# Ten xbc products and the qx products from seven part products, with the weight sums of xbc on GpSimd

## The edit

In each layer of the first block, xbc chunks 2 to 11 are made from seven part products; their weight sums are made by GpSimd (`weights_by_pool`) with a semaphore of its own, the token sums and the joins by VectorE, and the joined pair goes straight into the buffer that the convolution reads. ScalarE then starts the convolution from that buffer rather than from PSUM. In each layer of the second block, qx chunks 1 to 3 are made in the same way, with the weight sums by VectorE. One half product of `branch_s` (`beside`) also moves ahead of the wait for `base_loaded` and the four transposes `turn`.

```diff
-PER1 = {"silu_ready": 2 * KF, ...
+BY_SEVEN = tuple(range(2, 12))
+PER1 = {"opened": 1 + len(BY_SEVEN), "silu_ready": 2 * KF, ...
...
         product(X, 0, lambda g: a(0, g), "B11", first, False)
         product(X, 1, lambda g: a(1, g), "B21", False, False)
-        e.wait_ge(sems.sum_by_dve, 4 * f + 4)
+        if f in BY_POOL:
+            e.wait_ge(sems.sum_by_pool, 4 * SUMMED[f] + 4)
+        else:
+            e.wait_ge(sems.sum_by_dve, 4 * SUMMED[f] + 4)
         product(Y, 2, lambda g: s(4, g), "B22", first, False)
...
-        spec += many(L, "xbc", 1, "dve") + many(L, "xbc", 11, "act", 1) + many(L, "z_s", 8, "dve") + ...
+        for i in range(12):
+            spec += [((L, "xbc_7", (BY_SEVEN.index(i), b)), "dve") for b in range(2)] if i in BY_SEVEN else many(L, "xbc", 1, "act" if i else "dve", i)
...
-        spec += many(L, "qx", 1, "dve") + many(L, "qx", 3, "act", 1) + both(L, "xo_out", PAIRS)
+        spec += both(L, "qx", X_HEADS) + both(L, "xo_out", PAIRS)
...
+def weights_by_pool(g, seven, ring, f):
+
+    e, sems, c = g.e, g.sems, FAST[f]
+    w = ring[:, c % RING, :].rearrange("p (i n) -> p i n", i=4)
+    s = seven.s[:, f % 2]
+    e.wait_ge(sems.w_loaded[c % RING], 16 * loads(c))
+    if f >= 2:
+
+        e.wait_ge(sems.w_used, FAST[f - 2] + 1)
+    e.tensor_tensor(s[:, 0, :], w[:, 2, :], w[:, 3, :], ALU.add).then_inc(sems.sum_by_pool, 1)
+    e.tensor_tensor(s[:, 2, :], w[:, 0, :], w[:, 2, :], ALU.subtract).then_inc(sems.sum_by_pool, 1)
+    e.wait_ge(sems.sum_by_pool, 4 * SUMMED[f] + 1)
+    e.tensor_tensor(s[:, 1, :], s[:, 0, :], w[:, 0, :], ALU.subtract).then_inc(sems.sum_by_pool, 1)
+    e.wait_ge(sems.sum_by_pool, 4 * SUMMED[f] + 3)
+    e.tensor_tensor(s[:, 3, :], w[:, 1, :], s[:, 1, :], ALU.subtract).then_inc(sems.sum_by_pool, 1)
...
     def conv_in(n):
...
-        if n == 0:
-
-            e.wait_ge(sems.bulk_read_dve, BULK.read(L, name, i))
-            for t in range(2):
-                ins = e.activation(dst[:, t, :], m.pad[:, 0, t, 3:3 + S], ACT.Identity, scale=col("xbc_w", 4 * t + 3),
+        if n == 0 or name == "xbc" and i in BY_SEVEN:
+
+            if n:
+                nth = BY_SEVEN.index(i)
+                part_by_act(a, m.seven_xbc, L, "xbc_7", nth)
+                e.wait_ge(sems.bulk_read_dve, BULK.read(L, "xbc_7", (nth, 1)))
+            else:
+                e.wait_ge(sems.bulk_read_dve, BULK.read(L, name, i))
+            for kk in range(2):
+                t = 2 * n + kk
+                ins = e.activation(dst[:, t, :], m.pad[:, n % 2, kk, 3:3 + S], ACT.Identity, scale=col("xbc_w", 4 * t + 3),
                                    bias=col("xbc_b", t))
             ins.then_inc(sems.opened, 1)
...
     pair_opened_by_dve(v, m, L, "xbc", m.pad[:, 0, :, 3:3 + S])
+    tokens_by_dve(v, m, m.seven_xbc, 3 * L + 1, TOKENS_FROM[L, "xbc_7"])
...
     for n in range(12):
+        if n in BY_SEVEN:
+            join(v, m.seven_xbc, L, "xbc_7", BY_SEVEN.index(n), in_place=True)
+            if ROWS_AT <= n < ROWS_AT + 8:
+                rows(n - ROWS_AT)
         conv(n)
-        if ROWS_AT <= n < ROWS_AT + 8:
+        if ROWS_AT <= n < ROWS_AT + 8 and n not in BY_SEVEN:
             rows(n - ROWS_AT)
...
-def first_pool(g, m, L, cst):
+def first_pool(g, m, L, cst, ring):
...
     feed_by_pool(g, m, L, "ffn1")
+    for i in range(len(BY_SEVEN)):
+        weights_by_pool(g, m.seven_xbc, ring, FAST_FROM[L, "xbc_7"] + i)
...
     for i in range(1, 12):
-        if i > 1:
+        if i in BY_SEVEN:
+            t.by_seven(L, "xbc_7", (BY_SEVEN.index(i),), m.seven_xbc, 3 * L + 1, opens=False)
+        elif i > 1:
             t.product((L, "xbc", i), xT)
...
     for i in range(4, 8):
         kv_rows(i)
+    beside()
     e.wait_ge(sems.base_loaded, 16 * BLOCKS * (L + 1))
     for q in range(4):
         turn(LEVELS[0] - 1, q)
-    beside()
...
-    for i in range(1, 4):
-        e.wait_ge(sems.bulk_done, BULK.filled(L, "qx", i))
-        b = bk[BULK.bank(L, "qx", i)]
-        e.activation(m.qx[:, 2 * i:2 * i + 2, :], pair(b), ACT.Copy).then_inc(sems.bulk_read_act, 1)
+    for i in range(1, X_HEADS):
+        part_by_act(a, m.seven, L, "qx", i)
...
+    weights_by_dve(v, m.seven, ring, FAST_FROM[L, "qx"] + 1)
     norm_by_dve(v, m, 3 * L + 2, cols("xattn_norm", 8))
-    pair_opened_by_dve(v, m, L, "qx", m.qx[:, 0:2, :])
+    tokens_by_dve(v, m, m.seven, 3 * L + 2, TOKENS_FROM[L, "qx"])
+    opened_by_dve(v, m, L, "qx", m.qx[:, 0, :], m.qx[:, 1, :])
+    for i in range(1, X_HEADS):
+        if i + 1 < X_HEADS:
+            weights_by_dve(v, m.seven, ring, FAST_FROM[L, "qx"] + i + 1)
+        join(v, m.seven, L, "qx", i, in_place=True, to=m.qx[:, 2 * i:2 * i + 2, :])
...
-    bank = t.open_bulk(L, "qx", 0)
-    t.opening((bank[:, 0:S], bank[:, S:2 * S]), (False, True), 3 * L + 2)
-    for i in range(1, 4):
-        t.product((L, "qx", i), xT, 3 * L + 2 if i == 1 else None)
+    t.by_seven(L, "qx", X_HEADS, m.seven, 3 * L + 2)
     for hd in range(X_HEADS):
         bank = t.open_chain(L, "xs", hd)
-        if hd:
-            e.wait_ge(sems.bulk_read_act, BULK.read(L, "qx", hd))
-        else:
-            e.wait_ge(sems.bulk_read_dve, BULK.read(L, "qx", 0))
+        e.wait_ge(sems.bulk_read_dve, BULK.read(L, "qx", (hd, 1)))
```

More of the change, by code:

```diff
@@ L226, in __init__ @@
         self.sum_by_dve = sem("sum_by_dve")
+        self.sum_by_pool = sem("sum_by_pool")
         self.tx_by_dve = sem("tx_by_dve")
@@ L239, in clear @@
         self.nc.all_engine_barrier()
-PER1 = {"silu_ready": 2 * KF, "conv_done": 24, "features_ready": 12, "qkv_tanh": 12, "qkv_ready": 12, "z_tanh": 8, "gates_ready": 7, "base_solved": 1, "zd_gated": 4,
+BY_SEVEN = tuple(range(2, 12))
+PER1 = {"opened": 1 + len(BY_SEVEN), "silu_ready": 2 * KF, "conv_done": 24, "features_ready": 12, "qkv_tanh": 12, "qkv_ready": 12, "z_tanh": 8, "gates_ready": 7, "base_solved": 1, "zd_gated": 4,
         "y_summed": 4, "small_by_dve": 4, "small_by_act": 5, "dt_ready": 1, "split_ready": 1,
@@ L428, in opening, with by_seven @@
                 ins.then_inc(sems.bulk_done, 1)
-    def by_seven(self, L, name, n, sums, norm=None, by_token=False):
+    def by_seven(self, L, name, n, sums, norm=None, by_token=False, opens=True):
         e, sems = self.e, self.sems
@@ L440, in ready @@
                 e.wait_ge(sems.tx_by_dve, TOKENS_FROM[L, name] + made[what])
-        for i in range(n):
+        for i in range(n) if isinstance(n, int) else n:
             X, Y = self.open_bulk(L, name, (i, 0)), self.open_bulk(L, name, (i, 1))
-            if norm is not None and i < OPENING[norm]:
+            if opens and norm is not None and i < OPENING[norm]:
                 self.opening((X[:, 0:S], Y[:, 0:S]), (True, True), norm, i > 0)
@@ L448, in by_seven @@
                 continue
-            new = norm is not None and i == OPENING[norm]
+            new = norm is not None and i == (OPENING[norm] if opens else 0)
             self.seven(sums, FAST_FROM[L, name] + i, range(GROUPS), X, Y, lambda what, g: where[what](g), True, True,
@@ L552, in bulk_jobs @@
         spec += both(L, "ffn1", KF) + both(L, "down1", PAIRS)
-        spec += many(L, "xbc", 1, "dve") + many(L, "xbc", 11, "act", 1) + many(L, "z_s", 8, "dve") + many(L, "qkv", 12, "act") + both(L, "z_d", 4) + both(L, "gate_s", 3)
+        for i in range(12):
+            spec += [((L, "xbc_7", (BY_SEVEN.index(i), b)), "dve") for b in range(2)] if i in BY_SEVEN else many(L, "xbc", 1, "act" if i else "dve", i)
+        spec += many(L, "z_s", 8, "dve") + many(L, "qkv", 12, "act") + both(L, "z_d", 4) + both(L, "gate_s", 3)
         spec += many(L, "branch_s", 4, "dve") + many(L, "gate_d", 4, "act") + many(L, "gate_s", 1, "act", 3) + many(L, "branch_s", 4, "dve", 4)
@@ L638, in multiply_fast @@
     FAST_FROM[L, name] = len(FAST) - opening
-    FAST.extend(range(at + opening, at + chunks))
+    FAST.extend(range(at + opening, at + chunks) if isinstance(chunks, int) else [at + i for i in chunks])
     PARTS_FROM[L, name], state[0] = state[0] - opening, state[0] + parts - opening
@@ L647 @@
     multiply_fast(_L, "down1", _L * CHUNKS1 + KF, KF // 2, PAIRS, False)
+    multiply_fast(_L, "xbc_7", _L * CHUNKS1 + 33, BY_SEVEN, len(BY_SEVEN), True)
     multiply_fast(_L, "z_d", _L * CHUNKS1 + 65, 4, 4, True)
@@ L663 @@
     multiply_fast(_L, "mix_out", _at + CHUNKS2 - 33 - 3 * PAIRS, PAIRS, PAIRS, True, opening=1)
+    multiply_fast(_L, "qx", _at + CHUNKS2 - 33 - 2 * PAIRS, X_HEADS, X_HEADS, True, opening=1)
     multiply_fast(_L, "xo_out", _at + CHUNKS2 - 33 - PAIRS, PAIRS, PAIRS, True, opening=1)
@@ L666 @@
     multiply_fast(_L, "down", _at + CHUNKS2 - KF // 2, KF // 2, PAIRS, False)
+BY_POOL = {FAST_FROM[_L, "xbc_7"] + _i for _L in range(DEPTH) for _i in range(len(BY_SEVEN))}
+SUMMED = [sum((_g in BY_POOL) == (_f in BY_POOL) for _g in range(_f)) for _f in range(len(FAST))]
 def feed(L, name):
@@ L727, in __init__ @@
         assert sums_at + 6144 + 2 * (2 * S + P) <= self.at
```

(27 more changed lines are left out.)

## The program it belongs to

```python
def first_block(...):
    for l in range(DEPTH):
        h = h + 0.5 * swiglu(rms_norm(h, ffn1_norm[l]), ffn1_w_in[l], ffn1_w_out[l])
        u = rms_norm(h, mix_norm[l])
        (z_s, xbc, dt_s, qkv, z_d, b_d, a_d, gate_s, gate_d) = jnp.split(u @ w_in[l], split_points, axis=-1)
        y_s = mamba2_branch(z_s, xbc, dt_s, ...)    # xbc = silu(causal_depthwise_conv(xbc, conv_w, conv_b))
        y_d = deltanet_branch(qkv, z_d, b_d, a_d, ...)
        merged = (jax.nn.sigmoid(gate_s) * (y_s @ ssm_w_branch[l])
                  + jax.nn.sigmoid(gate_d) * (y_d @ dn_w_branch[l]))
        h = h + merged @ w_out[l]
        h = h + 0.5 * swiglu(rms_norm(h, ffn2_norm[l]), ffn2_w_in[l], ffn2_w_out[l])

def memory_cross_attention(h, mem_n, w_xq, w_xkv, w_xo):
    q = (h @ w_xq).reshape(bsz, seq, X_HEADS, X_HEAD_DIM)
    k, v = jnp.split(mem_n @ w_xkv, 2, axis=-1)
    s = jnp.einsum("bshd,bmhd->bhsm", q, k) * (X_HEAD_DIM ** -0.5)
    pr = jax.nn.softmax(s, axis=-1)
    o = jnp.einsum("bhsm,bmhd->bshd", pr, v).reshape(bsz, seq, D_MODEL)
    return o @ w_xo
```

## The kernel as it stood

| | us |
|---|---|
| median of 3 runs | 3310.29 (3309.13 to 3310.73) |
| time of the profiled execution | 3310.39 |
| its span in the profile | 3308.6 |
| TensorE busy (matmul) | 3268.2 (99%) |
| VectorE busy | 2231.6 (67%) |
| ScalarE busy | 651.5 (20%) |
| GpSimd busy | 232.0 (7%) |

### Its profile

How to read it: one execution, slowest core, us unless ns; L and a number is a source line. 1 busy time by engine, 2 the same in 40 slices (tenths; PEclk the granted TensorE clock), 3 DMA queues, 4 the chain that set the end, 5 groups by cost and what they waited for, 6 DMA issues and landing times.

```text
span 3308.6 us, 57002 instructions
## 1 busy us (share of the span) xinstructions
PE 3268.2 (99%) x24006; PEld 3068.3 (93%) x24006; DVE 2231.6 (67%) x5019; ACT 651.5 (20%) x1455; POOL 232.0 (7%) x308
## 2 busy tenths in 40 slices
PE   9999999999999999999999999999999999999998
PEld 8998888899999988888999999978999999888998
DVE  5645575477666445764676698875687798865785
ACT  1113233221111132331211101202211111212211
POOL 0200000000102000001001000200012000200031
PEclk9999999999999999999999999999999999999999
DMA  5443344244444433333444444344344444343443
GB/s 199 166 154 140 127 141 137 83 153 166 166 166 168 164 140 128 137 134 105 164 166 166 153 166 167 130 152 153 123 171 163 163 171 166 122 147 127 158 173 130
DMA packets 85408, 496.96 MB, mean 150 GB/s; under 512 B 20864, under 2 KB 25376, under 8 KB 26144
## 3 DMA queue, kind: packets, MB, share of 16 engines
q1 hardware_dynamic: 71840, 490.63, 42.4%
q10 hardware_dynamic: 13312, 2.67, 0.4%
HBM read 491.16 MB, written 2.11 MB: 149 GB/s over the span
## 4 chain that ended last, share of the span: by engine, by line
PE 89%; DVE 7%; ACT 1%; DMA 1%; issue 1%; ACTq 0%; SPq 0%; DVEq 0%
PE bank L336 81%; PE bank L1895 1%; DVE arena L969 1%; DVE arena L967 1%; DVE arena L971 1%; DVE arena L1431 1%; PE bank L491 1%; DVE arena L1679 1%; DVE arena L1682 1%; DVE arena L966 0%; PE bank L2626 0%; PE bank L2563 0%; PE bank L1967 0%; PE bank L1960 0%; PE bank L1871 0%
## 5 line engine op out<-in xcount | busy, mean ns | idle before, releaser
L336 PE MATMUL bank<-arena 128*128 128x128 f32 x8256 | 976.2, 275 | 2.4 <-DVE arena L971 2.3
L336 PEld LDWEIGHTS bank<-arena 128*128 128x128 f32 x8256 | 948.4, 192 | 3.2 <-DVE arena L971 3.2
L336 PE MATMUL bank<-arena,ring 128*128 128x128 f32 (+1 forms) x5952 | 941.3, 311 | 5.8 <-DMA ring<-w 5.8
L336 PE MATMUL bank<-xT,ring 128*128 128x128 f32 (+1 forms) x5696 | 939.3, 321 | 1.9 <-DVE arena L930 1.9
L336 PEld LDWEIGHTS bank<-arena,ring 128*128 128x128 f32 x5952 | 851.0, 192 | 68.2 <-issue 16.6
L336 PEld LDWEIGHTS bank<-xT,ring 128*128 128x128 f32 x5696 | 844.2, 191 | 66.0 <-DVE arena L930 2.6
L966 DVE TENSOR_TENSOR arena<-ring 128x512 f32<-128x512 f32 x312 | 215.3, 690 | 131.3 <-PE bank L336 112.8
L922 ACT ACTIVATE arena<-bank 128x128 f32<-128x128 f32 x270 | 75.1, 278 | 1042.7 <-PE bank L336 1037.3
L1003 DVE TENSOR_TENSOR arena<-arena,bank 128x256 f32<-128x256 f32 x270 | 112.9, 418 | 194.1 <-ACT arena L922 193.5
L971 DVE TENSOR_TENSOR arena<-ring,arena 128x512 f32<-128x512 f32 x312 | 219.0, 702 | 10.8
L967 DVE TENSOR_TENSOR arena<-ring 128x512 f32<-128x512 f32 x312 | 220.5, 707 | 0.0
(11 more groups left out here) (302 smaller groups left out, 2367.2 us busy)
## 6 DMA issues: line engine op xcount, KB each, us to landing
ring<-w SPq DMA_DIRECT2D x461, 1024.0 KB, 4.8
hT<-hT_d SPq DMA_DIRECT2D x4, 256.0 KB, 4.7
ring<-w SPq DMA_DIRECT2D x4, 256.0 KB, 5.3
arena<-blocks_d ACTq DMA_DIRECT2D x4, 256.0 KB, 5.4
arena<-memT_d SPq DMA_DIRECT2D x1, 1024.0 KB, 7.6
outT<-hT SPq DMA_DIRECT2D x4, 256.0 KB, 2.5
cst<-cst_d SPq DMA_DIRECT2D x1, 860.5 KB, 8.9
arena<-dmask_d SPq DMA_DIRECT2D x1, 768.0 KB, 9.0
```

The costliest lines, as they stand in the source:

```text
L336: ins = self.e.matmul(out, lhsT, rhs, start=start, stop=stop)
```

## Timing with the edit

Slower: a run takes 0.77% more time than it did.

The kernel after takes 3334.2 us (3331.89 to 3337.5) against 3309.71 us before (both medians of four runs): 1.0077 times the time, 95% interval 1.0063 to 1.0091, so 24.5 us slower.

The account below looks back on a forecast made before the run. TensorE was taken to set the pace where the change acts. Gross gain 17 us, losses 9, idle time filled 3.5: about -12 us, with some allowance for contention, giving 3299 us, range 3286 to 3321.

Parts of the forecast that it names:

- VectorE's work on a chunk: xbc stage: join on VectorE, ScalarE's step and convolution estimated together at 6.1 us per chunk, just under TensorE's period.
- TensorE's new period: xbc stage: TensorE's time per chunk with seven part products, about 6.7 us with transposes, expected to set the pace.
- an engine whose cost is its own time: GpSimd's weight sums in xbc: four operations of about 1.45 us, 5.8 us a chunk, said to fit the period.
- allowance for contention: Unsized allowance included in the forecast after the sum -17 + 9 - 3.5, about -12 us, giving 3299.
- The other side of the forecast: GpSimd's sums each wait out a 2.9 us convolution: 8.7 us a chunk instead of 7.35, about 3328; slower 0.20.
- A chunk by seven part products: TensorE, xbc and qx: 6.25 us clear of stalls against 6.91 plain, 0.66 us less per chunk, 17 us gross.
- The loss of 4 us a layer in the banks and at the ends: TensorE only one product ahead: 2 us at first join, 1 at running sums, 1 at last features; 8 in all.
- qx was forecast at 3 us: Six qx chunks by seven part products, 0.66 us less each, with joins costing about 1 us in all.
- Moving half a product of `branch_s` ahead of the wait for the solved blocks: Moved `beside` fills 3.5 us of the 6.01 us TensorE sat idle for the solved blocks, first layer only.

## Looking back

### Why the prediction was wrong

The forecast was 3299 us, about 12 us faster; measured were 3334.2 us, 24.5 us slower.

**The main cause.** GpSimd's sums of weights stretch VectorE's convolution, which was counted at its length without them. An operation of the convolution that meets a 128x512 operation of GpSimd takes up to 1.49 us instead of 0.48: four of the six in eight of the twelve convolutions of each layer, 64 operations of 1.41 us in the mean. The ring on VectorE (join 1.63 us, ScalarE's two operations 1.1, convolution 6.12) then needs 8.85 us a chunk, and TensorE, which before the change took 7.35 us a chunk, waits for it. With the very same kernel, but GpSimd's operations one column wide (the sums left out), the convolution's operation took 0.479 us in the mean, the xbc stage 90.7 us instead of 113, and the kernel 3286.2 us: the width of these operations alone is worth 48 us.

**It takes both.** The four kernels make a table:

| | GpSimd idle in the xbc stage, or one column wide | 128x512 operations on GpSimd |
|---|---|---|
| xbc by plain products | 3299.3 us with the other two parts; 3309.0 us before (as measured beside these runs) | 3312.0 us on the kernel before |
| ten xbc products from seven part products | 3286.2 us | 3334.2 us |

Seven part products without the wide operations gain 13.1 us (3299.3 to 3286.2); by the traces 9.9 us of that lie in the two xbc stages and 4.1 us in the first layer's solve, where TensorE no longer waits. GpSimd's operations alone cost 2.9 us (3309.0 to 3312.0, within the uncertainty none); together they cost 34.9 (3299.3 to 3334.2). With plain products the stretched convolution, up to 6.5 us there, has no join beside it, and 7.35 us of TensorE hide it. The join and ScalarE's step behind it, 2.7 us, take the room in which it would have been hidden.

**The step that failed.** The prediction put VectorE's work on a chunk (join, ScalarE's step, convolution) at 6.1 us, "just under TensorE's new period" of 6.7 us, so that TensorE would set the pace. Without GpSimd that ring is about 5.2 us (join 1.63, ScalarE 1.1, convolution 2.46), so the estimate was even a safe one; with GpSimd's sums beside it, it measured 8.85 us and set the pace itself. The prediction treated GpSimd as an engine whose cost is its own time. That time was forecast rightly, 5.8 us a chunk (measured 5.5 from the first start to the last end), and it does fit the period. What was not asked is what VectorE does meanwhile: the "allowance for contention" in the sum comes to less than 1 us (3310.3 - 17 + 9 - 3.5 is 3298.8), and the contention measured 48.

**The other side of the forecast.** The way to a slower kernel was seen as GpSimd waiting for VectorE, from an operation of 14.61 us in the stage with the long convolution of the second block, and priced at 3328 us. (Its own terms, 1.35 us more for each of twenty chunks and the gains elsewhere, add up to about 3331.) The time was near, the mechanism the wrong way round, so the nearness is luck: in the xbc stage GpSimd never took over 1.72 us, and VectorE waited. The profile before had the evidence right behind that very operation. In the groups of the stretch from 2128 to 2146 us, where GpSimd's 128x512 operations (L2490) ran, the operation of that convolution, L2264, which has the same shape and inputs as the one in xbc, stood at a mean of 527 ns:

```profile
L2264 DVE SCALAR_TENSOR_TENSOR arena<-arena,par 128x256 f32<-128x256 f32 x39 | 17.1, 527 | 0.0
L2490 POOL TENSOR_TENSOR arena<-arena 128x512 f32<-128x512 f32 x2 | 15.9, 7962 | 345.2 <-ACT arena L2140 345.2
```

The timeline of VectorE parts that mean. Up to 2142.4 us, with GpSimd's long operation (from 2128.92 us) beside them, its operations follow one another every 0.4 us; from 2144.41 us, with GpSimd's short ones beside them, three take 3.76 us:

```profile
2125.69 16.72 DVE L2264 SCALAR_TENSOR_TENSOR arena<-arena,par 128x256 f32<-128x256 f32 x42
2142.31 2.17 DVE L2266 TENSOR_SCALAR arena<-arena,par 128x256 f32<-128x256 f32 x2
2144.41 3.76 DVE L2264 SCALAR_TENSOR_TENSOR arena<-arena,par 128x256 f32<-128x256 f32 x3
```

Taken one by one over the whole trace before, 80 of its 480 operations overlapped GpSimd's for over half their time: the 12 beside short GpSimd operations took 1.22 us in the mean, the 68 beside the two long ones (14.61 us, one in each layer) 0.49, and the other 400 took 0.48. The question that a mean over the run hides is answered by splitting the operations by what the other engine did.

**What the traces agree with.** The Trainium skill says this in "SBUF — State Buffer", section "SBUF: two separate sides": GpSimd shares one pair of SBUF ports with VectorE, an operation of VectorE with two SBUF inputs needs it too (against a GpSimd operation that reads SBUF), and whoever starts first holds it for the whole instruction. The traces of the xbc stage agree: a 0.48 us operation with both tensors in SBUF became 1.48 us, GpSimd's 1.45 us in between kept its length, and the join's operations, which take one input from PSUM, were not touched: of one of them (L1040 in the kernel after), 58 ran while GpSimd worked elsewhere in the kernel, at 0.417 us, and 238 alone, at 0.416. The two operations of 14.61 us do not follow from a lock for one instruction: GpSimd was held there through more than thirty of VectorE's.

**What was right.** A chunk by seven part products takes TensorE 6.25 us where nothing is in the way, 0.66 less than the plain 6.91, as forecast. The loss of 4 us a layer in the banks and at the ends was too high: with GpSimd's operations one column wide, the stage gained 5.0 us of the 6.6, so 1.6 were lost, 1.35 of them in the one wait that is taken as that for a bank. qx was forecast at 3 us and gave 4.

**What was sized wrongly.** Moving half a product of `branch_s` ahead of the wait for the solved blocks was put at 3.5 us, in the first layer only. With the xbc part undone the two solves were 6.7 us shorter (4.6 and 2.15). The idle time in the first layer fell from 6.01 to 2.42 us, 3.6 as forecast, but TensorE's granted clock also fell behind the idle stretch: the windows of the trace before show half speed, 1.2 GHz (the columns are length, busy times with counts, clock, DMA share, GB/s), and 16 transposes that take 1.91 us at full clock took 3.68, the half product behind them 4.40 instead of 3.62. With the half product moved, less work ran at that clock.

```profile
602.00:610.00 8.00, 2.00 (x18) 1.69 (x16) 4.89 (x8) 0.60 (x1) 0.00 (x0) 0.89 0.64 154
610.00:614.00 4.00, 3.99 (x18) 3.90 (x19) 0.00 (x0) 2.07 (x4) 0.00 (x0) 0.50 0.00 0
```

And the second layer had an idle stretch as well, of 1.93 us, which the move filled:

```profile
1527.38 1.96 PE L1938 MATMUL bank<-cst,arena 128*128 128x128 f32 x16 [1.93 <-DMA arena<-base_d]
```

### What to carry to other kernels

Before work is moved to GpSimd, look at what VectorE runs at that time: a VectorE operation with two tensors from SBUF can become as long as the GpSimd operation that it meets (0.48 to 1.48 us here), while operations with an input from PSUM kept their length. Price it on the chain of the stage and not by busy shares: alone the contention cost 2 us a stage, the rest of it hidden by TensorE, and the join was hidden too; only the sum of the two passed TensorE's period. And where one event releases both engines, as the end of a join does here, they meet chunk after chunk, so the whole overlap has to be counted.

### What was not expected of the hardware

GpSimd's operations met no slowdown worth naming in the xbc stage (1.27 to 1.72 us, against 1.45 in the row of the trace before). In the stage with the long convolution one operation in each of the two layers took 14.61 us while VectorE ran without a gap, and both ended 1.1 us after the last of that run of VectorE's operations: in one place VectorE waits, in the other GpSimd. It is not only a matter of who was running first: in the first xbc stage of the kernel after, GpSimd's operation at 249.71 us came into a convolution that VectorE had run without a gap since 247.66 us, and was done in 1.54 us. No run here was made to tell what decides it. The norm's operations at the start of the stage were stretched in the same way, from 0.48 to 0.87 us in the mean of eight, because GpSimd's first sums fall on them; with GpSimd's operations alone on plain products the stage was 2 us longer a layer (97.6 us against 95.6), and there TensorE's only wait in it, 1.4 us, was for the norm.
